# Split outer products in the scan, and gate sums in the merge gates' fills

## The edit

The outer products of blocks 4 to 13 take `kd` and the rows as high and low parts, in three fp32r passes. ScalarE makes the high parts, VectorE the low parts, in memory that the ring buffers and `w_hi` have free at that time. The eight gate tiles are fetched after attention, behind named weight quarters, and their dots stand in the fills of the merge gates; a copy of silu(c) is kept for them (`c_late`). The key totals (`key_totals`) move to the end of the step that makes the keys. Before the scan, scale and shift tiles arrive in smaller pieces, in another order, and the masks are made later.

```diff
-GATE_SLOT = (0, 1, 2, 3, 0, 1, 4, 5)
+GATE_SLOTS = 4
+GATE_BEHIND = {20: (0, 1), 22: (2, 3), 28: (4,), 31: (5,), 32: (6,), 35: (7,)}
-ADA_TILES = ((0, 1), (2, 3), (4, 5), (6,), (7,))
+ADA_TILES = ((0, 1), (2,), (3,), (4,), (5,), (6,), (7,))
+SPLIT_FROM = 4
...
             def gate(j):
-                if j in (4, 5):
-                    sp.wait_ge(gate_summed, j - 3)
-                elif j == 7:
-                    sp.wait_ge(xr_squared, len(SQUARE_ORDER))
-                sp.dma_start(gate_tiles[:, GATE_SLOT[j], :], ada_t[16 + j]).then_inc(gate_loaded[j], 16)
+                if j < GATE_SLOTS:
+                    sp.wait_ge(pv_full, UNITS)
+                else:
+                    sp.wait_ge(gate_summed, j - GATE_SLOTS + 1)
+                sp.dma_start(gate_tiles[:, j % GATE_SLOTS, :], ada_t[16 + j]).then_inc(gate_loaded[j], 16)
...
 # TensorE, outer(s)
-                if i == 0:
-                    pe.wait_ge(kd_ready, p + 1)
+                if s < SPLIT_FROM:
+                    if i == 0:
+                        pe.wait_ge(kd_ready, p + 1)
+                else:
+                    pe.wait_ge(rows_lo_ready, s - SPLIT_FROM + 1)
+                    if i == 0:
+                        pe.wait_ge(kd_lo_ready, p - SPLIT_FROM // 2 + 1)
...
-                        last = mm(o, kd_of(p)[:, i, a], rows_of(s)[:, b], start=s == 0, stop=s == PREFIX - 1)
+                        if s < SPLIT_FROM:
+                            last = mm(o, kd_of(p)[:, i, a], rows_of(s)[:, b], start=s == 0, stop=False)
+                        else:
+                            last = three(o, kd_high_of(p)[:, i, a], kd_low_of(p)[:, i, a], rows_high_of(s)[:, b], rows_low_of(s)[:, b],
+                                         False, s == PREFIX - 1)
...
 # VectorE
+            def kd_split(p):
+
+                dve.wait_ge(kd_hi_ready, p - SPLIT_FROM // 2 + 1)
+                dve.wait_ge(totals_ready, p - SPLIT_FROM // 2 + 1)
+                V.tensor_tensor(kd_low_of(p)[:], kd_of(p)[:], kd_high_of(p).bitcast(F32), ALU.subtract).then_inc(kd_lo_ready, 1)
+
+            def rows_split(s):
+
+                dve.wait_ge(rows_hi_ready, s - SPLIT_FROM + 1)
+                V.tensor_tensor(rows_low_of(s), rows_of(s), rows_high_of(s).bitcast(F32), ALU.subtract).then_inc(rows_lo_ready, 1)
...
                 if p == OWN:
                     w_low(0)
                     w_low(1)
-                else:
-                    j = min(2 * p - 8, 6)
-                    gate_sum(j)
-                    gate_sum(j + 1)
-                log_decay(p - 1, lambda: key_totals(p - 2))
+                log_decay(p - 1)
+                if p < PAIRS:
+                    rows_split(2 * p - 2)
...
+                if p < OWN:
+                    rows_split(2 * p - 1)
                 if p <= OWN:
                     weighted_keys(p - 1)
+                    key_totals(p - 1)
+                    kd_split(p - 1)
...
             gate_output(1)
+            gate_sum(0)
             normalise_output()
+            gate_sum(1)
             for n in range(2, 8):
                 splits(("zm", n))
                 if 3 <= n < 7:
                     y_low(n + 1)
+                gate_sum(n)
...
 # ScalarE
                 if q == EARLY_SPLITS[0]:
-                    act.wait_ge(gate_summed, 6)
+                    act.wait_ge(g_done, 10)
                 if q == LATE_SPLITS[0]:
-                    act.wait_ge(gate_summed, KB)
                     act.wait_ge(acc_full, BLOCKS)
-                    act.wait_ge(g_done, PREFIX - 2)
+                    act.wait_ge(g_done, PREFIX)
...
+            def kd_high(p):
+
+                act.wait_ge(kd_ready, p + 1)
+                A(kd_high_of(p), kd_of(p)[:], ACT.Copy).then_inc(kd_hi_ready, 1)
+
+            def rows_high(s):
+                act.wait_ge(*rows_landed(s))
+                if s == SPLIT_FROM:
+                    act.wait_ge(scale_summed, KB)
+                if 8 <= s < 10 or s == 13:
+                    act.wait_ge(g_done, s - 3 if s < 10 else 11)
+                if s in (11, 12):
+                    act.wait_ge(acc_full, s + 2)
+                A(rows_high_of(s), rows_of(s), ACT.Copy).then_inc(rows_hi_ready, 1)
```

More of the change, by code:

```diff
@@ L142, in build @@
     squares = place("squares", [P, D], at=w_hi_at + 20 * D)
-    gate_tiles = place("gate_tiles", [P, 6, D], at=w_hi_at)
+    rows_hi = place("rows_hi", [P, 4, D], F32R, at=w_hi_at)
+    rows_hi_more = place("rows_hi_more", [P, D], F32R, at=scan_more_at)
+    rows_lo = place("rows_lo", [P, XR_RING - XR_MORE, D], F32R, at=scan_rows_at)
+    rows_lo_more = place("rows_lo_more", [P, XR_MORE, D], F32R, at=rows_more_at + 8 * D)
+    kd_hi = place("kd_hi", [P, 2, 2, 256], F32R, at=w_lo_at + 28 * D)
     h_at = cursor[0]
@@ L184, in build @@
     vb = put("vb", [P, TB, 512])
+    final_at = scan_keys_at + 4 * (4 * NT + 2 * NTH + 2 * NT + TB * 512)
     final_row = put("final_row", [P, D])
+    c_late = place("c_late", [P, D], at=final_at)
+    gate_tiles = place("gate_tiles", [P, GATE_SLOTS, D], at=scan_rows_at)
     early_at = cursor[0]
@@ L192, in build @@
     la_lo = place("la_lo", [P, 2, 2, 256], F32R)
+    kd_odd_at = cursor[0]
     kd_odd = place("kd_odd", [P, 2, 256])
+    kd_odd_lo = place("kd_odd_lo", [P, 2, 256], F32R, at=kd_odd_at)
     put = packer(early_at, cursor[0])
@@ L203, in build @@
     kd = place("kd", [P, 2, 256])
+    kd_lo = place("kd_lo", [P, 2, 256], F32R, at=w_al_at)
     w_al_raw = place("w_al_raw", [LOW_RANK_ROWS, 256], at=w_al_at)
@@ L239, in build @@
     gates = (product, gate_b[:].rearrange("p (i k) n -> p i (k n)", i=TB))
-    small = place("small", [P, 280])
+    small = place("small", [P, 288])
     assert cursor[0] <= nc.sbuf_usable_end, (cursor[0], nc.sbuf_usable_end)
@@ L258, in build @@
     mod, gscale = cell(24), cell(8)
-    c_tanh, c_two = cell(KB), cell(KB)
+    c_tanh, c_two, scale_rest = cell(KB), cell(KB), cell(KB)
     shift, gate_col = mod[:, 0:8], mod[:, 16:24]
@@ L268, in build @@
     eps_col = cell(1)
-    assert used[0] <= 280, used
+    assert used[0] <= 288, used
     bank = [nc.alloc_psum_tensor(f"bank{i}", [P, 512], F32) for i in range(8)]
@@ L335, in kd_of, with kd_high_of, kd_low_of, rows_high_of @@
         return (kd, kd_odd)[p % 2]
+    def kd_high_of(p):
+        return la_hi[:, 1] if p == OWN - 1 else kd_hi[:, p % 2]
+    def kd_low_of(p):
+        return (kd_lo, kd_odd_lo)[p % 2]
+    def rows_high_of(s):
+        if s < 10:
+            return rows_hi[:, s % 4, :]
+        return {10: rows_hi_more[:], 11: xt_hi[:, 0].rearrange("p k n -> p (k n)"), 12: xt_hi[:, 1].rearrange("p k n -> p (k n)"),
+                13: rows_hi_more[:]}[s]
+    def rows_low_of(s):
+        return in_ring(rows_lo, rows_lo_more, s)
     def cols_raw_of(s):
@@ L438, in quarter @@
                     sp.wait_ge(shift_summed, KB)
-                    if q == 3:
-                        sp.wait_ge(g_done, XR_RING)
+                    if q in (3, 7):
+                        sp.wait_ge(g_done, {3: XR_RING, 7: PREFIX - 2}[q])
                 else:
@@ L455, in _ @@
             ada(ada_scale, 1, scale_loaded, 1)
+            ada(ada_scale, 1, scale_loaded, 2)
             rows(1)
-            ada(ada_scale, 1, scale_loaded, 2)
             sp.dma_start(wkz_raw[:, 4:, :], wkz_in[:, 4:, :]).then_inc(wkz_loaded[1], 16)
-            ada(ada_scale, 1, scale_loaded, 3)
-            ada(ada_scale, 1, scale_loaded, 4)
+            for i in range(3, len(ADA_TILES)):
+                ada(ada_scale, 1, scale_loaded, i)
             rows(2)
@@ L467, in _ @@
             sp.dma_start(tables[:, TABLES_FIRST:], tables_in[:, TABLES_FIRST:]).then_inc(consts_loaded, 16)
+            ada(ada_shift, 0, shift_loaded, 1)
             rows(4)
[L469 to L472, removed]
+            for i in range(2, len(ADA_TILES)):
+                ada(ada_shift, 0, shift_loaded, i)
             rows(5)
@@ L491, in _ @@
                         rows(s)
-                for j in (2 * p - 6, 2 * p - 5):
-                    gate(j)
                 for q in range(*{3: (0, 0), 4: (0, 0), 5: (0, 3), 6: (3, 6)}[p]):
@@ L499, in _ @@
                 quarter(q)
+                for j in GATE_BEHIND.get(q, ()):
+                    gate(j)
                 if q == 4 * P_BR[1] + 3:
                     sp.wait_ge(yT_full, 8)
+                    sp.wait_ge(gate_summed, KB)
                     sp.dma_start(final_row[:], final_g.partition_broadcast(P)).then_inc(final_loaded, 16)
@@ L740, in key_sum @@
             def key_sum():
-                pe.wait_ge(ksum_ready, 1)
+                pe.wait_ge(totals_ready, OWN - SPLIT_FROM // 2)
                 pe.wait_ge(g_read, 4)
@@ L933, in _ @@
             keys_plain(3, range(KB))
-            key_shift((0, 1))
+            key_shift((0, 1, 2))
             block_turn(4)
             keys_plain(4, range(KB))
-            key_shift((2, 3, 4, 5))
+            key_shift((3, 4, 5))
             key_shift((6, 7))
@@ L941, in _ @@
```

(85 more changed lines are left out.)

13 lines of the change are left out of this document (5 added, 8 removed).

## The program it belongs to

```python
mod = silu(c) @ ada_w + ada_b
shift, scale, gate = jnp.split(mod, 3, axis=-1)
h = rms_norm(x, g_norm) * (1.0 + scale) + shift
qa, ka, va, ga, qb, kb, vb, gb, za, zm = split_columns(h @ w_in)
ya = swa_sink_attention(qa, ka, va, sinks) * silu(ga)       # window of 128
log_alpha = log_sigmoid(za @ w_alpha + b_alpha) / 16.0
# S_c = diag(decay of c) S_{c-1} + sum_{s in c} (k_s * decay after s) v_s^T ; o_t = q_t^T S_{chunk(t)}
yb = rms_norm(gla_chunk_causal(qb, kb, vb, log_alpha), g_head) * silu(gb)
merge = sigmoid(zm)                                          # one gate per branch
merged = merge[0] * (ya @ w_br_a) + merge[1] * (yb @ w_br_b)
out = rms_norm(x + gate * (merged @ w_out), final_g)         # float32 throughout
```

## Baseline

| | before |
|---|---|
| median of 3 runs | 338.05 us (337.31 to 354.24) |
| profiled execution | 339.12 us |
| its span, slowest core | 337.3 us (cores 331.2 to 337.3) |
| TensorE busy | 312.9 us (93%) |
| VectorE busy | 214.2 us (64%) |
| ScalarE busy | 172.8 us (51%) |
| chain that ended last | TensorE 69%, VectorE 11%, DMA 10%, ScalarE 3% |
| granted clock, mean of the slowest core | 0.988 |

### One profiled run, no edit

How to read it: one execution, slowest core, us unless ns; L and a number is a source line. 1 busy time by engine, 2 the same in 40 slices (tenths; PEclk the granted TensorE clock), 3 DMA queues, 4 the chain that set the end, 5 groups by cost and what they waited for, 6 DMA issues and landing times.

```text
span 337.3 us, 4688 instructions; the slowest of 8 cores (331.2 to 337.3 us)
## 1 busy us (share of the span) xinstructions
PE 312.9 (93%) x1756; PEld 248.9 (74%) x1756; DVE 214.2 (64%) x444; ACT 172.8 (51%) x324; POOL 19.3 (6%) x17
## 2 busy tenths in 40 slices
PE   4968988799969999999999999999999999999992
PEld 4957766755738666777899877887778888888892
DVE  1363985738366879884647498656477446667734
ACT  2457626768335655644552675704544537545323
POOL 0000000000000000000000111100000000234131
PEclk9999999999996999999999999999999999999999
DMA  7999974417984299200163370055364365856003
GB/s 179 320 311 330 331 274 136 180 64 228 275 297 179 67 329 355 111 0 2 30 221 128 123 246 5 0 205 166 131 249 116 142 243 184 319 183 247 4 0 124
DMA packets 16554, 59.30 MB, mean 176 GB/s; under 512 B 1890, under 2 KB 2068, under 8 KB 16404
## 3 DMA queue, kind: packets, MB, share of 16 engines
q1 hardware_dynamic: 15972, 57.44, 50.2%
q10 hardware_dynamic: 560, 1.57, 1.7%
HBM read 57.95 MB, written 1.05 MB: 175 GB/s over the span
## 4 chain that ended last, share of the span: by engine, by line
PE 69%; DVE 11%; DMA 10%; ACT 3%; SPq 3%; issue 2%; DVEq 0%; ACTq 0%
PE bank L547 16%; PE bank L549 16%; PE bank L548 16%; PE bank L676 11%; DMA ada_shift<-in_ada_t 7%; DMA gate_tiles<-in_ada_t 3%; DVE ada_shift L1030 3%; SPq L434 2%; DVE w_lo L1194 1%; PE bank L784 1%; PE bank L658 1%; PE bank L575 1%; DVE wkz_lo L1047 1%; SPq L417 1%; PE bank L651 1%
## 5 line engine op out<-in xcount | busy, mean ns | idle before, releaser
L1194 DVE TENSOR_TENSOR w_lo<-w_raw,w_hi 128x1024 fp32r<-128x1024 f32 x52 | 63.5, 1255 | 28.6 <-ACT w_hi L1583 28.4
L1583 ACT ACTIVATE w_hi<-w_raw 128x1024 fp32r<-128x1024 f32 x52 | 52.5, 1052 | 3.3 <-DMA w_raw<-in_w_panels 3.3
L547 PE MATMUL bank<-w_hi,h_hi 128*128 128x512 f32 x112 | 44.9, 401 | 0.0
L549 PE MATMUL bank<-w_hi,h_lo 128*128 128x512 f32 x112 | 43.8, 391 | 0.0
L548 PE MATMUL bank<-w_lo,h_hi 128*128 128x512 f32 x112 | 43.7, 390 | 0.0
L676 PE MATMUL bank<-xr_raw,kd 128*128 128x512 f32 x64 | 28.8, 592 | 0.0
L547 PEld LDWEIGHTS bank<-w_hi,h_hi 128*128 128x128 f32 x112 | 21.0, 188 | 4.7 <-issue 0.7
L549 PEld LDWEIGHTS bank<-w_hi,h_lo 128*128 128x128 f32 x112 | 21.0, 188 | 4.5
L548 PEld LDWEIGHTS bank<-w_lo,h_hi 128*128 128x128 f32 x112 | 21.1, 188 | 4.0
L676 PEld LDWEIGHTS bank<-xr_raw,kd 128*128 128x128 f32 x64 | 11.6, 190 | 11.6 <-issue 11.5
L547 PE MATMUL bank<-h_hi,w_hi 128*128 128x256 f32 (+1 forms) x64 | 19.2, 300 | 0.0
(11 more groups left out here) (259 smaller groups left out, 692.7 us busy)
## 6 DMA issues: line engine op xcount, KB each, us to landing
w_raw<-in_w_panels SPq DMA_DIRECT2D x52, 512.0 KB, 4.9
xr_raw<-in_x_rows SPq DMA_DIRECT2D x12, 512.0 KB, 11.6
gate_tiles<-in_ada_t SPq DMA_DIRECT2D x8, 512.0 KB, 9.2
xt_raw<-in_x_cols SPq DMA_DIRECT2D x7, 512.0 KB, 9.6
ada_shift<-in_ada_t SPq DMA_DIRECT2D x3, 1024.0 KB, 17.6
ada_scale<-in_ada_t SPq DMA_DIRECT2D x2, 1024.0 KB, 16.5
xt_raw_more<-in_x_cols SPq DMA_DIRECT2D x3, 512.0 KB, 14.1
h_raw<-in_x_own SPq DMA_DIRECT2D x1, 1280.0 KB, 8.7
```

Source lines behind the costliest of these rows:

```text
L547: mm(o, a_hi, b_hi, start=start, stop=False)
L549: return mm(o, a_lo, b_hi, start=False, stop=stop)
L1194: V.tensor_tensor(w_lo[:, r], w_raw[:, r], w_hi[:, r].bitcast(F32), ALU.subtract).then_inc(w_ready, 1)
L1583: A(w_hi[:, q % RING], w_raw[:, q % RING], ACT.Copy).then_inc(w_hi_ready, 1)
```

## Forecast, written ahead of the run

The prediction took TensorE to bound the scan over earlier blocks. From 338 us it took 6.9 (outer products), 6.2 (gate tiles) and 1 (masks), and added 4 for VectorE's limit and fresh waits: 328 us, range 322 to 336.

## Measured

New time over old: 1.0303, so slower.

The changed kernel takes 348.05 us (median of 4 runs, 347.01 to 348.81) against 337.97 us before: a ratio of 1.0303, 95% interval 1.0266 to 1.0339. It is 3.0% slower. The profiled execution took 348.81 us, its cores 338.1 to 347.0 us.

A forecast was written before the change was run, and what follows sets the result against it.

The forecast's parts named there:

- Three passes make a block of outer products 0.7 us cheaper: Scan over earlier blocks: a block takes 2.75 us instead of 3.44 us, so ten blocks give back 6.9 us.
- VectorE and ScalarE: 4 us given back: Scan: row and key splits make VectorE the limit of two or three steps, 3 us; fresh TensorE waits, 1 us.
- Gate tiles out of the scan: 6.2 us: Scan step near 97 us: TensorE's 3.0 us wait for la_lo and 3.2 us of lowered clock both go.
- Masks later in the early phase: 1 us: Before the last shift sums, where VectorE was the limit: masks leave that stretch, saving about 1 us.
- Eight dots fit in the merge gates' fills: Merge gates: VectorE busy 10.37 of 20 us, so eight dots of 1.22 us should fit unseen.
- The rival story: Scan: VectorE falls behind every step, TensorE waits some 2 us in five, clock falls; about 343 us; slower given 0.04.

## Looking back

### Why the prediction was wrong

The main cause is the split work that VectorE and ScalarE do in each scan step. With the splitting alone undone (the key totals back in their old place with it), the scan from step 4 to its end took 72.6 us; with it 81.8 us, and 73.0 us before the change. In it TensorE waited 5.7 us (1.0 us before) for VectorE's part of the decay logits' input and 3.8 us (nothing before) for the low parts of the weighted keys. The second cause is the fetch of 4 MB of gate tiles among the weights. With both undone the kernel took 343.18 us, where the changed one took 352.55 us and the one before 343.84 us on the same chip. Point by point:

- **Three passes make a block of outer products 0.7 us cheaper (6.9 us in ten).** The mechanism and its size were right: on the chain of waits a block took 2.75 us in place of 3.44 us. The step that failed is that the saving would reach the end. In a scan step TensorE next makes the decay logits, and those wait for their transposed input zaT, which VectorE makes after a fixed row of other work behind the weighted keys. The kernel before already waited there: on its profiled core the logits at 127.07 us followed an outer block with 0.64 us of idle time that ended with VectorE's zaT. A faster block behind which a wait already stands makes that wait longer. With all splits made and waited for, but each product made plain, TensorE waited 1.41, 1.94 and 0.29 us for zaT; with three passes 2.09, 2.63 and 0.97 us. Of the 5.4 us that the passes saved TensorE in that stretch, 1.7 us shortened it.
- **VectorE and ScalarE: 4 us given back, 3 us where VectorE is the limit of two or three steps and 1 us for fresh waits of TensorE on splits.** This was mis-sized, and by the wrong measure. I compared busy time with the length of a step; in the changed kernel VectorE was busy only 58.7 us of 81.8 us. What counts is what stands in its program between the weighted keys and what TensorE waits for. There the change put the key totals (1.0 us, formerly in a gap while ScalarE made the high part of the log decays) and the key split (0.69 us). From weighted keys to logits it became 8.52 us instead of 6.64 us. ScalarE's high part of the keys (0.63 us) set the time only once that work was out of the way: with the low parts left out and the key totals in their old place it was still 7.91 us. The fresh waits, put at 1 us, were 3.8 us. TensorE's idle time in the scan rose from 1.3 us to 10.1 us and the clock's share from nothing to 4.1 us. The Trainium skill says of ScalarE and VectorE, in "Perfetto Trace Analysis", Tensor Engine Instruction, that they are strict FIFO. By that rule a small operation is as late as all that was put ahead of it, and the trace agrees: zaT, 0.41 us long, ended a wait of 2.10 us.
- **Gate tiles out of the scan: 6.2 us.** This was the loss of the slowest core, taken as that of the kernel. In that step the eight cores of the kernel before waited between nothing and 3.0 us for the low part of the log decays, and only the two that waited longest, 2.8 and 3.0 us, had a lowered clock in the scan. With both costs of the change taken away the kernel gained 0.3% on the one before (0.1 to 0.6%), about 1 us, for this term and the next together.
- **Masks later in the early phase: 1 us.** The traces do not show it: the last matmul of the shift row began at 49.3 us on the median core before and at 49.5 us after.
- **Eight dots fit in the merge gates' fills.** Right for VectorE: with the dots at full size and an eighth of the fetch, TensorE idled for at most 0.2 us on any core from the last attention product to the second read of the state. What the prediction left out is that their 4 MB had to come there too. Weight quarters took 7.8 us to land instead of 4.8 us, one on the chain 12.07 us, and on the slowest core that stretch of 29.1 us became 35.3 us, 3.5 us of it by the clock.
- **The rival story,** TensorE waiting some 2 us in each of five steps with the clock falling, at 343 us, is what came: waits of 2.1, 2.6 and 1.0 us for zaT, 3.8 us more for low parts of the keys, and a time of 348.05 us. It was given 4 in 100, because I looked at shares of busy time in windows instead of following one step's waits around.

### What to carry to other kernels

Before you make an operation cheaper, look at what the engine waits for right behind it: if an idle time with a releaser on another engine already follows, the saving turns into waiting. Price added work on a helper engine by its place, as the distance from the input that the step gets to the output that the step waits for, and not by that engine's free time; and add the wait for each new operand that the work makes. When work is moved, move its bytes in the sum as well, and take a wait seen on the slowest core as worth only what the other cores share of it.

### What the hardware showed that I had not expected

The granted clock fell without any idle time. With an eighth of each gate tile fetched and all else as in the changed kernel, here on one core while TensorE was all but always busy:

```profile
core 3: us, PE busy (x) PEld busy (x) DVE busy (x) ACT busy (x) POOL busy (x), PEclk, DMA share, GB/s
265.00:270.00 5.00, 5.00 (x25) 4.08 (x24) 3.79 (x5) 4.03 (x5) 0.00 (x0) 0.96 0.70 275
270.00:275.00 5.00, 4.95 (x20) 3.79 (x19) 3.00 (x5) 1.54 (x2) 0.00 (x0) 0.81 0.59 147
275.00:280.00 5.00, 5.00 (x21) 4.14 (x21) 4.35 (x5) 3.01 (x5) 0.00 (x0) 0.81 1.04 334
280.00:285.00 5.00, 5.00 (x21) 4.13 (x21) 3.10 (x6) 1.38 (x3) 0.00 (x0) 0.85 0.74 279
```

The timeline of TensorE shows that 0.81 is no mixture of full speed and half speed (2.4 and 1.2 GHz): three passes of one fill in that stretch, then three of a fill 15 us earlier, at a granted clock of 1.00:

```profile
276.90 0.43 PE L578 MATMUL bank<-w_hi,h_hi 128*128 128x512 f32 x1
277.16 0.43 PE L579 MATMUL bank<-w_lo,h_hi 128*128 128x512 f32 x1
277.42 0.43 PE L580 MATMUL bank<-w_hi,h_lo 128*128 128x512 f32 x1
```

```profile
261.44 0.39 PE L578 MATMUL bank<-w_hi,h_hi 128*128 128x512 f32 x1
261.67 0.39 PE L579 MATMUL bank<-w_lo,h_hi 128*128 128x512 f32 x1
261.89 0.39 PE L580 MATMUL bank<-w_hi,h_lo 128*128 128x512 f32 x1
```

The passes start 0.26 us apart, evenly, in place of 0.23 us. The Trainium skill describes, in "TensorE: Matmul & The Clock Gate", Seeing it yourself, a peak-current limiter that takes a whole die to 13/16 of the clock (81.2%, 1.95 GHz). By that figure my estimate for 512 columns is 0.263 us, and the trace agrees. With the whole die it does not agree: between 40 and 50 us, and again between 180 and 190 us, cores 2 and 3 had a granted clock of 0.81 and cores 0 and 1, on the same die in the same execution, 1.00. In the first measurement neither kernel lost any clock between the second read of the state and the first merged transpose; on the two chips of the later runs the clock's share there reached 7.3 us on a core, in kernels with idle time and without. The kernel before shows the difference too: the lowest mean clock of its cores was 0.982 in the first measurement, 0.964 to 0.968 on one chip of the later runs, where it took 340.27 us, and 0.941 to 0.958 on the other, where it took 343.84 us. So chips differ in what a saved wait is worth. Why the short fetches alone brought so little (a ratio of 1.0235 in place of 1.0266 to 1.0303) is settled only so far: the idle time went, and on that chip the clock's share in the stretch was 4.2 us. Whether the busier TensorE caused it was not tried.
